# Expert products four at a time with 32 slots each, and rows added to their tokens by products

### Which function is being tuned?

```python
def hierarchical_moe(h, w_rg, b_rg, w_re, b_re, w_gate, w_up, w_down):
    ...
    g_prob = jax.nn.softmax((tok @ w_rg + b_rg).astype(jnp.float32), axis=-1)
    g_w, g_idx = lax.top_k(g_prob, 1)
    ...
    e_w, e_idx = lax.top_k(jax.nn.softmax(e_sel, axis=-1), TOP_K)
    e_w = e_w / jnp.sum(e_w, axis=-1, keepdims=True)
    weights = (g_w * e_w).astype(h.dtype)
    expert = (g_idx * EXPERTS_PER_GROUP + e_idx).reshape(-1)
    order = jnp.argsort(expert)
    inv = jnp.argsort(order)
    xs = tok[order // TOP_K]
    sizes = jnp.bincount(expert, length=N_EXPERTS).astype(jnp.int32)
    hg = lax.ragged_dot(xs, w_gate, sizes)
    hu = lax.ragged_dot(xs, w_up, sizes)
    ys = lax.ragged_dot(jax.nn.silu(hg) * hu, w_down, sizes)
    ys = ys[inv].reshape(N, TOP_K, D)
    out = jnp.einsum('nkd,nk->nd', ys, weights)
    return out.reshape(B, T, D)
        # in second_block, after it:
    x = x + ga2 * rmsnorm(y, ln2_post[l])
```

### Which lines change?

Experts go in eight quads instead of 16 pairs: each of four experts takes a quarter of TensorE's columns and 32 slots. An expert with more than 32 rows needs an overflow block, and there are places for 16 of them, four quads in 12 phases. All phases gather into the same four buffers (before, two pairs of buffers alternated), so the gathers of a phase wait until the phase before has used its weights. The scatter to HBM, the zeros and the reading back are gone. Instead a matrix of gated one-hot slots (`share`) is built on VectorE for each of the 12 quads, and four products of 512 columns add its rows (`Y`) into four PSUM banks that are kept to the end. The tail works from those banks. The gather of `f` is issued by GpSimd, four for each phase, 48 in all. The third of the buffers that are used once now holds the twelfth load instead of the fifth, and VectorE computes the overflow table by other formulas. The diff, cut to its core:

```diff
 HG_C = 32
 NEXP = 32
 MODS = 12
-CAP = 64
-OVER = 8
-NPAIR = NEXP // 2
+CAP = 32
+OVER = 16
+NQUAD = NEXP // 4
 WBUF = 13
-ONCE = (12, 13, 4)
+ONCE = (12, 13, 11)
 LOAD_ORDER = [i for i in range(WBUF + len(ONCE)) if i != ONCE[2]] + [ONCE[2], *range(WBUF + len(ONCE), 3 * NEXP)]
...
-def phase_at(p):
-    f = p - PHASE_FROM
+QUADS = [tuple(range(e, e + 4)) for e in range(0, NEXP, 4)]
+OVERS = [tuple(range(e, e + 4)) for e in range(NEXP, NEXP + OVER, 4)]
+PHASES = [(o, kind) for o in range(len(OVERS)) for kind in ("ga", "gb", "dn")]
+def phase_before_turn(q):
+    f = 2 * q - 3
     return (f,) + PHASES[f] if 0 <= f < len(PHASES) else (None, None, None)
+def phase_after_down(q):
+    f = 2 * q - 2
...
-            sp.wait_ge(s_scat[0], 16 * (len(Y_ORDER) // 2))
-            sp.wait_ge(s_scat[1], 16 * (len(Y_ORDER) // 2))
-            for t in range(2):
-                for j in range(2):
-                    r0 = T2 * j + P * t
-                    sp.dma_start(yl[:, t, j, :], spread[r0:r0 + P, :]).then_inc(s_yl[t], 16)
             for t in range(2):
                 for h in range(2):
                     sp.wait_ge(s_tail_dve.sem, s_tail_dve.after("done", t, h))
                     sp.dma_start(out[0, t * P:(t + 1) * P, 512 * h:512 * h + 512],
-                                 yl[:, t, 1, 512 * h:512 * h + 512]).then_inc(s_out, 16)
+                                 yo[:, t, 512 * h:512 * h + 512]).then_inc(s_out, 16)
             sp.wait_ge(s_out, 64)
...
+            def load_overflow(f, o, kind):
                 if f == 0:
-                    pool.wait_ge(s_over.sem, s_over.after())
-                if f < 2:
-                    pool.wait_ge(s_w_used.sem, s_w_used.after(CHUNKS[EXPERTS_AT + ONCE[f]]))
+                    for once in ONCE[:2]:
+                        pool.wait_ge(s_w_used.sem, s_w_used.after(CHUNKS[EXPERTS_AT + once]))
                 else:
-                    q_, kind_ = PHASES[f - 2]
-                    pool.wait_ge(s_w_used.sem, s_w_used.after((kind_, 0, OVERS[q_][1]), 0))
-                for half_, e in enumerate(OVERS[q]):
-                    pool.indirect_dma_start(out=wo[2 * (f % 2) + half_][:, :], out_offset=None, in_=expert_rows(kind),
+                    o_, kind_ = PHASES[f - 1]
+                    pool.wait_ge(s_w_used.sem, s_w_used.after((kind_, 0, OVERS[o_][3]), 0))
+                for i, e in enumerate(OVERS[o]):
+                    pool.indirect_dma_start(out=wo[i][:, :], out_offset=None, in_=expert_rows(kind),
                                             in_offset=bass.IndirectOffsetOnAxis(ap=wrow[:, e - NEXP:e - NEXP + 1], axis=0),
-                                            bounds_check=NEXP * P - 1, oob_is_err=False).then_inc(s_small if f % 2 == 0 else s_gather, 16)
...
-                if p == NPAIR - 1:
-                    pool.wait_ge(s_w_used.sem, s_w_used.after(("gb", 0, OVERS[-1][1]), 0))
+                                            bounds_check=NEXP * P - 1, oob_is_err=False).then_inc(s_gather, 16)
+            pool.wait_ge(s_over.sem, s_over.after())
+            fill(wo[0][:, :], 0.0)
+            fill(wo[2][:, :], 0.0)
+            for f, (o, kind) in enumerate(PHASES):
+                load_overflow(f, o, kind)
+                if f == 10:
+                    pool.wait_ge(s_slot_a.sem, s_slot_a.after(NQUAD - 1))
+                    pool.wait_ge(s_slot_b.sem, s_slot_b.after(NQUAD - 1))
+                    pool.wait_ge(s_slot_a.sem, s_slot_a.after("over", len(OVERS) - 1))
+                    pool.wait_ge(s_slot_b.sem, s_slot_b.after("over", len(OVERS) - 1))
                     pool.dma_start(gain[:, :], spread[SLOTS + ROW_GAIN2:SLOTS + ROW_GAIN2 + 1, :].broadcast_to([P, D])).then_inc(s_gains, 16)
-                if kind == "dn":
-                    if q == 0:
...
+            def y_left(four):
+                y = Y_ORDER.index(four)
+                act.wait_ge(s_down.sem, s_down.after(y))
                 if y:
-                    act.wait_ge(s_scat[y % 2], 16 * (y // 2 + y % 2))
-                act.activation(Yb[:, y % 2, 0:512], ps[4 + 2 * (y % 2)][:, :], ACT.Copy).then_inc(s_y_left.sem, s_y_left.event(y))
+                    act.wait_ge(s_summed_y.sem, s_summed_y.after(y - 1))
...
+            def shares(y):
+                four = Y_ORDER[y]
+                slot = slot_of[:, four[0] // 4:four[0] // 4 + 1] if four[0] < NEXP else slot_of_o[:, (four[0] - NEXP) // 4:(four[0] - NEXP) // 4 + 1]
+                if y >= 2:
+                    dve.wait_ge(s_summed_y.sem, s_summed_y.after(y - 2))
+                g = share[y % 2]
+                dve.scalar_tensor_tensor(g[:, :], row_at[:, :], slot, row_gate[:, :], ALU.is_equal, ALU.mult).then_inc(s_share.sem, s_share.event("both", y))
+                dve.wait_ge(s_share.sem, s_share.after("both", y))
+                dve.tensor_tensor(g[:, 0:T2], g[:, 0:T2], g[:, T2:2 * T2], ALU.add).then_inc(s_share.sem, s_share.event(y))
...
+            def by_weight(t):
+                for h in (1, 0):
+                    dve.wait_ge(s_resid.sem, s_resid.after("last", t, h))
+                    if h == 0:
+                        dve.wait_ge(s_tail_act.sem, s_tail_act.after("tail_sq", t, 0))
+                    cs = slice(512 * h, 512 * h + 512)
+                    dve.tensor_tensor(yo[:, t, cs], ps[ACC_BANK[t][h]][:, :], gain[:, cs], ALU.mult).then_inc(s_tail_dve.sem, s_tail_dve.event("tail_g", t, h))
                 for h in range(2):
-                    dve.wait_ge(s_resid.sem, s_resid.after("last", t, h))
-                    cs = slice(512 * h, 512 * h + 512)
-                    dve.tensor_tensor(yl[:, t, 1, cs], ps[LAST_BANK[t][h]][:, :], yl[:, t, 1, cs], ALU.add).then_inc(s_tail_dve.sem, s_tail_dve.event("tail_z", t, h))
...
+            def quarters_wide(kind, bank, x, weights, four, by_tiles=False):
                 cs = slice(0, 256) if kind == "ga" else slice(256, 512)
                 for j in range(8):
                     if by_tiles and j % 4 == 0:
                         pe.wait_ge(s_slot_a.sem, s_slot_a.after("tiles", j // 4))
                         pe.wait_ge(s_slot_b.sem, s_slot_b.after("tiles", j // 4))
-                    for half_, e in enumerate(ab):
-                        mm = pe.matmul(ps[bank][CAP * half_:CAP * half_ + CAP, cs], x[:, half_, j, :],
-                                       weights[half_][:, 256 * j:256 * j + 256], start=(j == 0), stop=(j == 7))
+                    for i, e in enumerate(four):
+                        mm = pe.matmul(ps[bank][CAP * i:CAP * i + CAP, cs], x[:, i, j, :],
...
+            def quarters_narrow(y, h_, weights, four):
+                if y:
+                    pe.wait_ge(s_y_left.sem, s_y_left.after(y - 1))
                 for h in range(2):
+                    if h and y:
+                        pe.wait_ge(s_y_right.sem, s_y_right.after(y - 1))
                     for j in range(2):
-                        for half_, e in enumerate(ab):
-                            rows = slice(CAP * half_, CAP * half_ + CAP)
-                            mm = pe.matmul(ps[4 + 2 * (y % 2) + h][rows, :], h_[:, j, rows],
-                                           weights[half_][:, 1024 * j + 512 * h:1024 * j + 512 * h + 512],
+                        for i, e in enumerate(four):
+                            rows = slice(CAP * i, CAP * i + CAP)
+                            mm = pe.matmul(ps[DOWN_BANK + h][rows, :], h_[:, j, rows],
+                                           weights[i][:, 1024 * j + 512 * h:1024 * j + 512 * h + 512],
                                            start=(j == 0), stop=(j == 1))
-                            if h == 0 and j == 1 and half_ == 1 and ab == PAIRS[-1]:
-                                mm.then_inc(s_resid.sem, s_resid.event("half"))
                             if h == 1 and j == 1:
                                 mm.then_inc(s_w_used.sem, s_w_used.event((("dn", 0, e), 0)))
...
+            def phase(f, o_, kind):
                 if kind == "ga":
-                    pe.wait_ge(s_slot_a.sem, s_slot_a.after("over", q))
-                    pe.wait_ge(s_slot_b.sem, s_slot_b.after("over", q))
-                    if q >= 1:
-                        pe.wait_ge(s_hut_copied.sem, s_hut_copied.after("over", q - 1))
-                if f % 2 == 0:
-                    pe.wait_ge(s_small, SMALL_ALL + 32 * (f // 2 + 1))
+                    pe.wait_ge(s_slot_a.sem, s_slot_a.after("over", o_))
+                    pe.wait_ge(s_slot_b.sem, s_slot_b.after("over", o_))
+                    if o_ >= 1:
+                        pe.wait_ge(s_hut_copied.sem, s_hut_copied.after("over", o_ - 1))
+                pe.wait_ge(s_gather, 64 * (f + 1))
+                weights = [w[:, :] for w in wo]
+                if kind == "dn":
...
-                if kind == "dn":
-                    y = Y_ORDER.index(OVERS[q])
-                    pe.wait_ge(s_hut_copied.sem, s_hut_copied.after("over", q))
...
+            def add_rows(y):
```

(221 more changed lines are left out.)

419 lines of the change are left out of this document (114 added, 305 removed).

### Where does the old version spend its time?

One profiled execution on the slowest core, in us unless ns is written; L12 is line 12 of the kernel. 1 busy time (PEld: TensorE's weight loads), 2 busy tenths in 40 slices (PEclk: granted clock), 3 DMA queues, 4 the chain that ended last, 5 costly groups with the idle time before them and its releaser, 6 DMA issues.

```text
span 1089.5 us, 20788 instructions
## 1 busy us (share of the span) xinstructions
PE 1060.6 (97%) x8464; PEld 917.4 (84%) x8464; DVE 688.6 (63%) x1304; ACT 521.7 (48%) x915; POOL 101.5 (9%) x169
## 2 busy tenths in 40 slices
PE   8999999999999999999999999999999999999994
PEld 6888999999999888889999999998899755555552
DVE  5685788888855667598888975778555621111114
ACT  4544666656544545485666554575463211111113
POOL 5010000000000000010000003000100022221210
PEclk9999999999999999999999999999998999999998
DMA  9664575777645455467687555744249699999994
GB/s 275 218 222 161 158 232 157 210 219 228 200 161 183 155 184 183 137 195 209 185 243 213 178 174 175 211 155 117 78 157 421 253 413 417 414 416 415 414 409 172
DMA packets 201919, 253.76 MB, mean 233 GB/s; under 512 B 21968, under 2 KB 181265, under 8 KB 189537
## 3 DMA queue, kind: packets, MB, share of 16 engines
q1 hardware_dynamic: 187406, 223.65, 60.5%
q0 software_dynamic: 14000, 28.63, 7.7%
q10 hardware_dynamic: 419, 0.16, 0.1%
HBM read 274.39 MB, written 11.55 MB: 262 GB/s over the span
## 4 chain that ended last, share of the span: by engine, by line
PE 84%; DVE 6%; ACT 4%; issue 2%; SPq 2%; DMA 2%; DVEq 0%; ACTq 0%; POOLq 0%
PE ps L925 18%; PE ps L926 17%; PE ps L927 17%; PE ps L3100 13%; PE ps L3113 6%; DVE wlo L879 1%; PE ps L818 1%; ACT whi L859 1%; PE ps L2664 1%; SPq L1071 1%; PE ps L3088 1%; DMA yl<-spread 1%; ACT xhi L884 1%; PE ps L3143 1%; PE ps L3045 1%
## 5 line engine op out<-in xcount | busy, mean ns | idle before, releaser
L925 PE MATMUL ps<-xhi,whi 128*128 128x272 f32 (+2 forms) x1312 | 386.1, 294 | 7.4 <-DVE xlo L894 3.0
L926 PE MATMUL ps<-xlo,whi 128*128 128x272 f32 (+2 forms) x1312 | 375.2, 286 | 0.0
L927 PE MATMUL ps<-xhi,wlo 128*128 128x272 f32 (+2 forms) x1312 | 374.1, 285 | 0.0
L879 DVE TENSOR_TENSOR wlo<-raw,whi 128x2048 fp32r<-128x2048 f32 (+1 forms) x112 | 252.1, 2253 | 96.1 <-ACT whi L859 95.8
L859 ACT ACTIVATE whi<-raw 128x2048 fp32r<-128x2048 f32 (+1 forms) x112 | 210.8, 1883 | 174.9 <-PE ps L927 174.5
L925 PEld LDWEIGHTS ps<-xhi,whi 128*128 128x128 f32 x1312 | 247.1, 188 | 16.4 <-issue 12.4
L926 PEld LDWEIGHTS ps<-xlo,whi 128*128 128x128 f32 x1312 | 247.1, 188 | 1.1 <-issue 0.5
L927 PEld LDWEIGHTS ps<-xhi,wlo 128*128 128x128 f32 x1312 | 246.9, 188 | 0.0
L925 PE MATMUL ps<-hhi,whi 128*128 128x272 f32 (+2 forms) x384 | 110.5, 288 | 0.0
L926 PE MATMUL ps<-hlo,whi 128*128 128x272 f32 (+2 forms) x384 | 109.3, 285 | 0.0
L927 PE MATMUL ps<-hhi,wlo 128*128 128x272 f32 (+2 forms) x384 | 109.0, 284 | 0.0
(11 more groups left out here) (527 smaller groups left out, 1772.4 us busy)
## 6 DMA issues: line engine op xcount, KB each, us to landing
raw<-in_w_up SPq DMA_DIRECT2D x88, 512.0 KB, 5.2
raw<-in_w_in SPq DMA_DIRECT2D x32, 1024.0 KB, 5.5
ada<-in_w_ada POOLq DMA_DIRECT2D x48, 512.0 KB, 5.2
raw<-in_w_down SPq DMA_DIRECT2D x16, 896.0 KB, 4.6
raw<-in_w_exp_gate SPq DMA_DIRECT2D x10, 1024.0 KB, 12.8
raw<-in_w_exp_up SPq DMA_DIRECT2D x10, 1024.0 KB, 16.2
raw<-in_w_exp_down SPq DMA_DIRECT2D x10, 1024.0 KB, 12.3
raw<-in_w_out SPq DMA_DIRECT2D x8, 1024.0 KB, 4.9
```

The lines of the kernel that those rows point to most:

```text
L879: dve.tensor_tensor(wlo[SLOT[n]][:, 0:nk, :], raw[n % RAW][:, 0:nk, :], whi[SLOT[n]][:, 0:nk, :].bitcast(F32), ALU.subtract).then_inc(s_w_ ...
L925: pe.matmul(dst, ah, bh, start=first, stop=False, **kw)
L926: pe.matmul(dst, ah, bl, start=False, stop=False, **kw)
L927: return pe.matmul(dst, al, bh, start=False, stop=last, **kw)
```

### What were the times without the change?

| what | value |
|---|---|
| time, median of three runs (lowest to highest) | 1091.73 us (1091.68 to 1092.75) |
| span of the profiled execution | 1089.5 us |
| TensorE (PE) busy | 1060.6 us, 97% of the span |
| VectorE (DVE) busy | 688.6 us, 63% |
| ScalarE (ACT) busy | 521.7 us, 48% |
| GpSimd (POOL) busy | 101.5 us, 9% |
| chain that ended last: TensorE's share | 84% |
| chain: line 3100 (gate and up of the experts) | 13% |
| chain: line 3113 (down of the experts) | 6% |
| DMA, mean over the span | 233 GB/s |
| DMA in the seven fortieths from about 872 to 1062 us | 409 to 417 GB/s |

### What was expected?

The chain of gathers and phases through one buffer set was taken to bound the kernel: first phase ends at 890 us, plus 11 x 17.2 us, near 1079, then 12 us and 8 us of tail: span 1099, timed 1101 us, range 1081 to 1115.

### Did it help?

The kernel now needs 4.3% more time.

| | before | after |
|---|---|---|
| time, median (lowest to highest) | 1092.24 us (1091.68 to 1093.38) | 1138.23 us (1136.97 to 1140.27) |
| ratio after to before, 95% interval | | 1.0428 [1.0410, 1.0446] |
| span of the profiled execution | 1089.5 us | 1137.6 us |
| TensorE busy | 1060.6 us, 97% | 1042.8 us, 92% |

A forecast was written before the change was run, and what follows sets the result against it.

The forecast's parts named there:

- The loads, not TensorE, are the floor of the stage: Experts' stage: TensorE gets faster than the weight loads, 30 us per quad of 12 MB, so the end moves little there.
- if the loads set the end: Other-side case: four gathers land in about 9 us, giving 1083 us with one overflow block; chance of faster 0.27.
- The tail gets 13 us shorter: Tail: scatter, 6.92 us of reading back and gating go, an addition comes, about 13 us less.
- One expert with more than 32 rows: Overflow: 63 rows of one pair seen in the scatter, so one expert probably has over 32 rows.
- that its loads hide behind the chain: Overflow block: its 3 loads, 8 us of transfers, are mostly hidden behind the gather chain.
- The chain of gather and phase sets the end: Overflow phases: gathers wait for the phase before; rounds of 17.2 us put the twelfth phase's end near 1079 us.
- The landing: Within a round: a phase's four gathers land 13.6 us after the burst's start.
- the term of the products: Within a round: TensorE's products of one phase take 3.5 us.
- the hand-over: Within a round: a semaphore brings 13.6 + 3.5 us to 17.2 us.
- The start of the chain: First overflow phase: it can end at about 890 us.

### Why was the prediction wrong?

The main cause of the 46 us: the change made twelve phases share one set of four buffers, so that four gathers of a phase could start only after the phase before had used the buffers, and TensorE waited for the gathers of eleven of the twelve, 60.0 us in all. Rounds of 20.8 us, gathers and then products, followed one another. With the same 48 gathers into two alternating sets of buffers (the second one taken from the ring of the weight loads) the kernel took 1093.1 us, with one gather a phase instead of four 1087.6 us, with the gathers of nine phases left out 1094.2 us, against 1138.2 us with the change and 1092.2 us before.

- **The loads, not TensorE, are the floor of the stage: held.** The forecast was that halving the experts' own products gains little, as 12 MB of weights a quad take 30 us; if the loads set the end, with one overflow block, 1083 us. With one gather a phase, where the loads do set it, the kernel took 1087.6 us, only 0.4% below the kernel before. So the gain that the quarters of the columns could bring was never there to be had in time.
- **The tail gets 13 us shorter: held.** Behind the last down products it was 25.3 us with the scatter and the reading back, and is 11.6 us.
- **One expert with more than 32 rows: held; that its loads hide behind the chain: failed.** The software queue moved 29.68 MB instead of 28.63 although 512 rows of 4 KB are no longer scattered: 3.15 MB more, three loads of 1.05 MB, one in each of the first three phases. They lie in the chain itself: the gathers of these three phases took 17.5 to 19.1 us from the first issue to the last landing, those of the next eight, which move nothing, 7.5 to 15.7 us. The difference is not the loads' alone, as in some of the later rounds the DMA engines had gaps.
- **The chain of gather and phase sets the end: the mechanism held, its size failed.** A round was put at 13.6 us of landing, 3.5 us of products and 0.1 us of hand-over, 17.2 us. It took 20.8 us. The landing was 14.1 us on average, nearly as forecast, but that is partly luck: it is the mean of 18.5 us in three rounds with a load and of 12.5 us in eight without. What failed is the term of the products, and behind it the hand-over (from the end of a phase to GpSimd's next issue, and from the landing to the first product): together they took 6.7 us instead of 3.6, the products 5.8 instead of 3.5 and the hand-over 0.9 instead of 0.1. The forecast took 3.45 us from a stretch in which TensorE never waited, at a granted clock of 1.00; the new chain itself makes TensorE wait before eleven of the twelve phases, the granted clock was 0.76 to 0.93 in each stretch of 20 us from 860 to 1120 us, and nine of the first ten phases ran for 5.4 to 6.7 us. The Trainium skill tells, on its page "TensorE: Matmul & The Clock Gate", in the section "HAM oscillation — how this bites in real kernels", of a kernel whose products start cold after each wait for a DMA; the trace agrees, with steps of 0.43 us behind a wait of 3.3 us and 0.22 us some 3 us later. GpSimd needs 0.7 to 0.8 us from the end of a phase to its next issue.
- **The start of the chain: failed by 10 us.** The first phase was to end at 890 us and ended at 899.9. Its gathers, one of which carries 1 MB of the overflow block, took 19.1 us from the first issue to the last landing instead of 13.6, and its products, at the lower clock behind that wait, 5.4 us instead of 3.5. The rest is the first issue: the forecast's sum puts it at 872.9 us, and it came at 875.3, behind 3.7 us in which GpSimd filled two of the four buffers with zeros. From there to the end of the twelfth phase it took 217.8 us instead of 189. These two excesses, 10 and 29 us, are the 39 us by which the span of 1137.6 us exceeds the forecast one of 1099.

What the lower clock costs by itself stays open. With the phases kept full and TensorE kept near the full clock by products that nobody reads, the kernel took 1142.9 and 1147.3 us, but those products lay in some of the rounds themselves. With the products of the last nine phases cut to a part, the kernel took 1117.1 us, and 28.1 us less of products and hand-over made eight rounds only 17.2 us shorter, because gathers then took 10.9 us longer to land. A part of what a slower phase costs in a round is given back by the landing.

How late a skipped gather lands (one whose row numbers lie out of bounds, so that it moves no weights) went with the weight loads under way. The four of one phase landed in 7.5 us from the first issue, where the loads stopped (DMA share 0.59 from 1010 to 1016 us), and those of the next phase in 15.7 us, with the DMA share at 1.01 to 1.02 from 1021 to 1037 us; neither moved any weights. The page "DMA: Bandwidth & Descriptors" of the Trainium skill says under its heading on queues, rings and completion order that each DMA engine goes round between the queues that have work, a packet at a time. These numbers fit that, but no run here shows the order of the packets.

### What carries over to other kernels?

A buffer that a transfer fills and an engine then reads makes a chain of landing and use as soon as there is only one of it: count the rounds and price one, however few bytes it moves, and then give it a second set before anything else. Take the price of an engine's part from a stretch in which that engine waits as it will in the new chain, since a wait can lower TensorE's clock for the work behind it. Where the transfers already fill a stage, fewer products on TensorE save next to nothing, and only the tail behind the last load is worth shortening.

### What did the runs show of the hardware that was not expected?

- Skipped gathers take transfer time although they move nothing. With 48 gathers, in two sets of buffers, the DMA engines moved 411 to 416 GB/s in the stretches from 920 to 1060 us, with one gather a phase 417 to 420 GB/s, and with no gather left from 960 us on 420 to 421 GB/s.
- A stall of TensorE can stop the loads: in the kernel after the change, whose loads wait for TensorE to free a buffer of the ring, the DMA engines' share fell to 0.64 from 943 to 951 us and to 0.59 from 1010 to 1016 us. With the gathers of the later phases left out it was 1.00 from 1010 to 1016 us.
- Filling TensorE's waits with products that nobody reads kept the granted clock at 0.98 to 1.00 from 960 to 1100 us, and it cost time rather than saved it.
